# Out-projection in four PSUM pairs, with its first two weight blocks interleaved: a two-layer recurrent decoder step on one core

## The chip, the cores and the metric

The kernel runs on one core of one Trainium2 chip. The metric is the device time of that core in microseconds; lower is better. Engines are named as in the profile: PE is TensorE (PEld its weight loads), DVE is VectorE, ACT is ScalarE, POOL is GpSimd, SP is SyncE, which only issues weight loads here.

## The reference, cut to what matters

Two layers, each a half-weighted SwiGLU block, a mixer of three branches with an out-projection, and a second SwiGLU block, over 544 tokens (512 of a prompt, 32 of samples) and 1024 features:

```
x = x + 0.5 * swiglu(rmsnorm(x, norm_ffn1), w_ffn1_in, w_ffn1_out)
xn = rmsnorm(x, norm_mix)
merged = gm[0] * y_ml + gm[1] * y_gla + gm[2] * y_lru     # three branches of xn
x = x + merged @ w_out                                    # the out-projection
x = x + 0.5 * swiglu(rmsnorm(x, norm_ffn2), w_ffn2_in, w_ffn2_out)
```

The change touches `merged @ w_out`, how it follows the last branch (`y_lru`: a short convolution, two 128x128 block gates, a linear recurrence, an elementwise product), and the sum of squares that the norm after it needs.

## The kernel before, in words

All activations stay in SBUF, features on the 128 partitions: `x` is 8 feature tiles of 128 x 544. Every fp32 product is made as three fp32r products: an operand is split into a high part (ACT rounds it to fp32r) and a low part (DVE subtracts the high part from the original), and PE adds high x high, low x high and high x low in PSUM (`three_pass`). A feature tile of output is 8 k-steps (one for each input tile) of 3 products x 2 halves of 272 tokens, 48 matmuls in all (`tile`).

**Weights** come in blocks of 128 x 2048 (two output tiles), numbered through the program. Block n lies in slot n % 2 of three two-slot buffers: `stage` (raw, loaded by SP), `wh` (high part: `split_hi`, ACT, L969) and `wl` (low part: `split_lo`, DVE, L1449). SP loads a slot of `stage` when the low part of its former block is done; `split_hi` waits for the load and for the last tile that read that slot of `wh`; PE waits in `block_ready` for the low part.

**PSUM** is eight banks: two pairs named `stream_a` and `stream_b` (`pair[0]`, `pair[1]`) for projection tiles, and four banks named `mix` (`Q`) for everything else of the mixer: attention scores, states, the LRU gates. The first blocks of an FFN use all four pairs in turn through the list `four = (pair[0], pair[1], Q[:, 2:4], Q[:, 0:2])`. Tiles are numbered through the program too. PE counts `tile_done`, DVE counts `tile_free` when it has read a tile. A tile by default waits until the tile two before it is freed (`tile_free >= t + 1`).

**The order of the work** is written out by hand: each engine has one program, and semaphores with counted values join them. There is no planner. Loops over heads, blocks and layers are hardware loops or unrolled Python.

**The stage around the change**, for each layer:

- LRU: four pairs of feature tiles (`lru_pair` on PE, ACT, DVE). Before the first pair DVE ends the last GLA head (`merge_head`), signals `heads_done`, and clears the 3 leading columns of `lxp` (L2239); then comes `conv(0)`, whose end (`l_xc`) PE awaits before the first block gates (L909). At the end of a pair DVE takes the branch gate tiles (L1440), and `merge(v)` (L2185 to L2189, five instructions) makes the tile `mh`, `ml` of the merged activations and counts `m_ready`. For the last pair both merges stand at its end, and then `split(4)`, the low part of the second out-projection block.
- Out-projection: 4 blocks of 2 tiles, in a hardware loop over 2 x 2 blocks. PE makes both tiles of a block, in `stream_a` and `stream_b`. In the even block of the loop the k-steps 0 to 5 of both tiles come first, and then 6 and 7 of both, because the activations of k = 6 and 7 are those of the last LRU pair: k = 6 waits for `m_ready` 7 of the layer, k = 7 for `m_ready` 8.
- DVE's side of it: `clear_acc` (restart of a chain of semaphore counts, memset of the sum of squares `acc`, L1475), and then for each tile `residual` (L1469, adds the PSUM tile to `x` and frees it) and `prepare` (L1455, the low part of the activations for the FFN, and L1464, which adds the squares to `acc`); after each two tiles `split_lo` of the block two further on (L1449).
- ACT's side: for each tile, once it is freed, the high part of the new activations (L973) and the squares (L1014); after each two tiles `split_hi` of the block two further on (L969). Ahead of its first tile it issues four small stores (L1407).

The next FFN's first tile follows directly, and needs all eight prepared tiles by its last k-step.

Of the kernel before, what the change touches and what calls it, by code (L numbers as in the profile page):

```python
# [27 lines left out]
P = 128  # L28
D = 1024
KT = D // P  # L30
# [41 lines left out]
OUT_BLOCKS, OUT_TILES = KT // 2, KT  # L72
BLK_MIX = FFN_BLOCKS
BLK_OUT = BLK_MIX + MIX_BLOCKS
BLK_FFN2 = BLK_OUT + OUT_BLOCKS
LAYER_BLOCKS = BLK_FFN2 + FFN_BLOCKS
TILE_MIX = FFN_TILES
TILE_OUT = TILE_MIX + MIX_TILES
TILE_FFN2 = TILE_OUT + OUT_TILES
LAYER_TILES = TILE_FFN2 + FFN_TILES  # L80
# [18 lines left out]
class Chain:  # L99
# [22 lines left out]
    def link(self, ins):  # L122
        self.n += 1
        ins.then_inc(self.sem, 1)
        self.eng.wait_ge(self.sem, self.n)
# [5 lines left out]
def trunk(nc, x_T, w_up1, w_down1, w_mix, w_gates, w_o, w_up2, w_down2, vec, b_if, w_lr2, w_ra, w_ri, consts, level_masks,  # L131
          m0, c0, n0, s0, h0, conv0, o_y, o_pc, o_pm, o_ps, o_ph, o_pconv,
          o_sc, o_sn, o_sm, o_ss, o_sh, o_sconv, rows_dram):
    with ExitStack() as ctx:
# [7 lines left out]
        x = sb("x", [P, KT, N])  # L142
# [3 lines left out]
        wh = sb("wh", [P, 2, W_SLOT], F32R)  # L146
        wl = sb("wl", [P, 2, W_SLOT], F32R)
# [6 lines left out]
        acc = sb("acc", [P, N])  # L154
# [78 lines left out]
        mh = sb("mh", [P, KT, N], F32R, lru)  # L233
        ml = sb("ml", [P, KT, N], F32R, lru)
# [18 lines left out]
        pair = [psum("stream_a", [P, 2, 512]), psum("stream_b", [P, 2, 512])]  # L253
# [65 lines left out]
        m_ready = sem("m_ready")  # L319
# [14 lines left out]
        def halves(ap):  # L334

            return ap.rearrange("p (a b) -> p a b", a=2)

        def banks(p):
            return p[:, :, 0:HALF]
# [132 lines left out]
        def _(pe):  # L472
# [7 lines left out]
            def block_ready(n):  # L480
                pe.wait_ge(split_done, n + 3)

            def tile(t, slot, k_tiles, width, col, act=(xh, xl), weights=(wh, wl), late=None, fresh=None,
                     count=1, ks=None, low=None, out=None, free=None):

                p = pair[slot] if out is None else out
                ks = ks or range(k_tiles)
                if ks[0] == 0:  # L490
                    pe.wait_ge(tile_free, t + 1 if free is None else free)
                for k in ks:
                    if late and k >= k_tiles - 2:
                        late(k_tiles - 1 - k)
                    if low is not None:
                        pe.wait_ge(low, k + 1)
                    if fresh is not None:
                        pe.wait_ge(acc_ready, fresh - (k_tiles - 1 - k))
                    c0_ = k * width + col
                    mm = three_pass(lambda h: p[:, h, 0:HALF],  # L500
                                    [lambda h, w=w: w[:, c0_:c0_ + P] for w in weights],
                                    [lambda h, a=a: a[:, k, h * HALF:(h + 1) * HALF] for a in act],
                                    k == 0, k == k_tiles - 1)
                if ks[-1] == k_tiles - 1:
                    mm.then_inc(tile_done, count)
# [390 lines left out]
            def lru_pair(L, i, j2):  # L896
# [19 lines left out]
                gates(1)  # L916
                pair_block(n + 2, t + 4, s0_)

            for L in range(DEPTH):
                ffn(L, 0, 0, 2 * L, L * (3 * KT) + KT, 3 * L)  # L920
                gate_block(L)
                mlstm_head(L, 0, first=True)
                with pe.Fori(1, HEADS) as i:
                    mlstm_head(L, i)
                gla_head(L, 0, first=True)
                with pe.Fori(1, HEADS - 1) as i:
                    gla_head(L, i)
                gla_head(L, HEADS - 1, last=True)
                with pe.Fori(0, KT // 4) as i:
                    lru_pair(L, i, 0)  # L930
                    lru_pair(L, i, 1)
                with pe.Fori(0, OUT_BLOCKS // 2) as i:
                    for j in range(2):
                        n = L * LAYER_BLOCKS + i * 2 + (BLK_OUT + j)
                        t = L * LAYER_TILES + i * 4 + (TILE_OUT + 2 * j)
                        block_ready(n)

                        for ks in (range(KT - 2), range(KT - 2, KT)) if j == 0 else (range(KT),):
                            for e in range(2):
                                tile(t + e, e, KT, 2 * P, e * P, act=(mh, ml), weights=(wh[:, j], wl[:, j]), ks=ks,  # L940
                                     late=lambda left: pe.wait_ge(m_ready, L * KT + (KT - left)))
                ffn(L, BLK_FFN2, TILE_FFN2, 2 * L + 1, L * (3 * KT) + 3 * KT, 3 * L + 2)
            pe.wait_ge(acc_ready, DEPTH * 3 * KT + KT)
            norm_squares().then_inc(norm_sum, 1)
# [482 lines left out]
        def _(dve):  # L1427
            chain = Chain(dve, dve_chain, init_done)
            link = chain.link
# [34 lines left out]
                tt_(acc[:], acc[:], sq[:], ALU.add).then_inc(acc_ready, 1)  # L1464
                dve.wait_ge(acc_ready, n_sq + 1)

            def residual(t, slot, m, scale):
                tile_ready(t)
                stt(halves(x[:, m, :]), banks(pair[slot]), scale, halves(x[:, m, :]),  # L1469
                    ALU.mult, ALU.add).then_inc(tile_free, 1)  # L1470
                dve.wait_ge(tile_free, t + 3)

            def clear_acc():
                chain.restart()
                link(dve.memset(acc[:], 0.0))  # L1475
# [635 lines left out]
            def lru_pair(L, i, j2, before):  # L2111
# [55 lines left out]
                def split(b):  # L2167

                    split_lo(n + b, (3 * j2 + b) % 2, 2 * D)
# [12 lines left out]
                def merge(v):  # L2182

                    dve.wait_ge(l_act, pr * 4 + (3 + v))
                    link(tt_(hseq[:, v, :], hseq[:, v, :], lyg[:, v, :], ALU.mult))  # L2185
                    link(tt_(br[:, v], br[:, v], hseq[:, v, :], ALU.mult))
                    link(tt_(br[:, v], br[:, v], merged[:, at(v), :], ALU.add))
                    link(dve.tensor_copy(mh[:, at(v), :], br[:, v]))
                    tt_(ml[:, at(v), :], br[:, v], mh[:, at(v), :].bitcast(F32), ALU.subtract).then_inc(m_ready, 1)  # L2189
                    dve.wait_ge(m_ready, pr * 2 + (v + 1))  # L2190
# [9 lines left out]
                take(t + 5, 1, br[:, 1])  # L2200
                if last:
                    merge(0)
                    merge(1)
                else:
                    lru_x(L, i + j2, 1 - j2, 0)
                split(4)
                return merge

            def mix(L):
                dve.memset(t8[:], 0.0).then_inc(tile_free, 1)  # L2210
                dve.wait_ge(tile_free, L * LAYER_TILES + (TILE_MIX + 3))
                tile_ready(L * LAYER_TILES + (TILE_MIX + 1))
                dve.tensor_copy(halves(raw[0:80]), banks(pair[1])[0:80]).then_inc(tile_free, 1)
                dve.wait_ge(tile_free, L * LAYER_TILES + (TILE_MIX + 4))
                chain.restart()
                link(dve.memset(val[:, :, DV:DV + 1], 1.0))
                link(dve.memset(val[:, NC, 0:DV], 0.0))
                link(dve.memset(Kf[:], 0.0))
                link(dve.memset(Qm[:], 0.0))
                reciprocal_norm(L * 3 + 1)  # L2220
                link(dve.reciprocal(rstdT[:], sdT[:]))
                gate_rows(L)
                dve.wait_ge(rows_ready, L + 1)
                mlstm_head(L, 0, first=True)
                chain.hold()
                with dve.Fori(1, HEADS) as i:
                    mlstm_head(L, i)
                gla_head(L, 0, first=True)
                chain.hold()
                with dve.Fori(1, HEADS - 1) as i:  # L2230
                    gla_head(L, i)
                chain.hold()
                gla_head(L, HEADS - 1, last=True)
                chain.restart()
                lru_x(L, 0, 0, 0)
                invert_root(L * (2 * HEADS) + (2 * HEADS - 1))
                merge_head(HEADS - 1, False, heads_done)
                dve.wait_ge(heads_done, L + 1)
                link(dve.memset(lxp[:, :, 0:3], 0.0))  # L2239
                merge = None  # L2240
                for i in range(KT // 4):
                    for j2 in range(2):
                        merge = lru_pair(L, i, j2, merge)
                dve.memset(t8[:], 0.0).then_inc(lru_done, 1)
                dve.wait_ge(lru_done, L + 2)
                clear_acc()
                with dve.Fori(0, OUT_BLOCKS // 2) as i:
                    chain.restart()
                    for j in range(2):
                        for e in range(2):  # L2250
                            m = i * 4 + (2 * j + e)
                            residual(L * LAYER_TILES + TILE_OUT + m, e, m, 1.0)
                            prepare(m, L * V_COLS + V_FFN2 + m, L * (3 * KT) + 2 * KT + m)
                        split_lo(L * LAYER_BLOCKS + i * 2 + (BLK_OUT + 2 + j), j, 2 * D)

                dve.wait_ge(state_stored, L * (16 * STORES) + 16 * STORES)
# [133 lines left out]
```

## Time and profile before

| | |
|---|---|
| three runs | 3016.58 us median (3016.06 to 3016.85) |
| the profiled execution's own time | 3016.17 us |
| its span, first to last instruction | 3014.0 us |
| mean granted TensorE clock | 0.997 |
| PE busy | 2953.7 us, 98% of the span, 24960 matmuls |
| DVE busy | 2272.4 us, 75% |
| ACT busy | 1340.8 us, 44% |
| DMA | 96 GB/s over the span |

The 2.2 us between the span and the time lie before the first and after the last recorded instruction. A row of a timeline is: start in us, length in us, engine, line, operation, output<-inputs, shapes, count, and in brackets the idle time before it with what ended it. PE's matmuls overlap: a row x2 of 0.41 us is followed by the next one 0.25 us later, so a k-step (three such rows) takes 0.75 us. The rows shown for PE are mostly the first of a k-step, the one from `mh,wh`.

### The profile page before, as it was taken

The numbers are of one execution on the slowest core, as the hardware profiler recorded it, in microseconds if no ns is written. First come the engines' busy times: TensorE is split into PE (matmuls) and PEld (weight loads), VectorE is DVE, ScalarE is ACT, GpSimd is POOL, SyncE is SP. The second block draws the span as 40 slices with busy tenths as digits, with TensorE's granted clock in tenths as the row PEclk, the third lists the DMA queues.
The fourth block names the chain that finished last, engine by engine and source line by source line (L and its number), as shares of the span: only waits on it lengthen the run. The fifth ranks groups of instructions, "written<-read, shape, count | busy, mean of one in ns | idle before, by whom it ended". The sixth has DMA issues, their size and how long they took to land.

```text
span 3014.0 us, 59955 instructions
## 1 busy us (share of the span) xinstructions
PE 2953.7 (98%) x24960; PEld 2904.6 (96%) x24960; DVE 2272.4 (75%) x3371; ACT 1340.8 (44%) x1733; POOL 12.9 (0%) x36
## 2 busy tenths in 40 slices
PE   8999999999999999999999999999999999999998
PEld 8999999999999999999999999999999999999997
DVE  8685777778788878585785857776878888695766
ACT  5463533334335655363553635333334466453543
POOL 1000000000000000000000000000000000000000
PEclk9999999999999999999999999999999999999999
DMA  3222332323222222232322323233222222222322
GB/s 131 104 98 91 98 109 97 131 96 112 99 89 94 80 83 85 94 103 84 104 78 98 106 97 98 95 127 122 94 93 96 94 91 91 86 78 91 112 84 72
DMA packets 60151, 292.73 MB, mean 97 GB/s; under 512 B 9385, under 2 KB 12265, under 8 KB 32073
## 3 DMA queue, kind: packets, MB, share of 16 engines
q1 hardware_dynamic: 45344, 241.43, 23.7%
q10 hardware_dynamic: 13984, 48.48, 4.4%
q8 instruction: 115, 1.88, 0.2%
q0 software_dynamic: 656, 0.52, 0.1%
q14 instruction: 52, 0.42, 0.0%
HBM read 268.90 MB, written 21.50 MB: 96 GB/s over the span
## 4 chain that ended last, share of the span: by engine, by line
PE 85%; DVE 9%; ACT 3%; issue 1%; DMA 1%; DVEq 0%; ACTq 0%; POOL 0%; POOLq 0%
PE stream_b L477 23%; PE stream_a L477 23%; PE mix L546 11%; PE stream_b L546 6%; PE stream_a L546 5%; PE stream_a L624 5%; PE mix L477 3%; DVE wl L1449 1%; PE mix L909 1%; PE stream_b L630 1%; PE mix L745 1%; PE mix L685 1%; DVE wl L1528 1%; PE mix L829 1%; PE mix L666 1%
## 5 line engine op out<-in xcount | busy, mean ns | idle before, releaser
L1449 DVE TENSOR_TENSOR wl<-stage,wh 128x2048 fp32r<-128x2048 f32 (+1 forms) x148 | 332.7, 2248 | 91.2 <-ACT wh L969 67.0
L969 ACT ACTIVATE wh<-stage 128x2048 fp32r<-128x2048 f32 (+1 forms) x134 | 252.1, 1882 | 318.6 <-PE stream_b L477 221.7
L477 PE MATMUL stream_a<-xh,wh 128*128 128x272 f32 x1280 | 271.0, 293 | 15.6 <-DVE xl L1455 13.2
L477 PE MATMUL stream_b<-xh,wh 128*128 128x272 f32 x1280 | 276.1, 297 | 0.0
L477 PE MATMUL stream_a<-xl,wh 128*128 128x272 f32 x1280 | 265.5, 289 | 0.0
L477 PE MATMUL stream_a<-xh,wl 128*128 128x272 f32 x1280 | 264.9, 288 | 0.0
L477 PE MATMUL stream_b<-xl,wh 128*128 128x272 f32 x1280 | 264.9, 288 | 0.0
L477 PE MATMUL stream_b<-xh,wl 128*128 128x272 f32 x1280 | 264.2, 288 | 0.0
L477 PEld LDWEIGHTS stream_a<-xh,wh 128*128 128x128 f32 x1280 | 202.6, 189 | 18.6 <-DVE wl L1449 13.1
L477 PEld LDWEIGHTS stream_b<-xh,wh 128*128 128x128 f32 x1280 | 201.8, 188 | 7.3 <-issue 3.3
L477 PEld LDWEIGHTS stream_a<-xh,wl 128*128 128x128 f32 x1280 | 201.9, 189 | 0.0
L477 PEld LDWEIGHTS stream_b<-xh,wl 128*128 128x128 f32 x1280 | 201.0, 188 | 0.0
L477 PEld LDWEIGHTS stream_a<-xl,wh 128*128 128x128 f32 x1280 | 200.8, 190 | 0.0
L477 PEld LDWEIGHTS stream_b<-xl,wh 128*128 128x128 f32 x1280 | 200.2, 189 | 0.0
L1028 ACT ACTIVATE wh<-wsum 128x512 fp32r<-128x512 f32 x144 | 90.6, 629 | 212.8 <-DVE wsum L1510 144.8
L1469 DVE SCALAR_TENSOR_TENSOR x<-stream_b,x 128x544 f32<-128x544 f32 (+1 forms) x56 | 40.6, 725 | 178.1 <-PE stream_b L477 176.5
L546 PE MATMUL mix<-th,wh 128*128 128x272 f32 x576 | 167.0, 290 | 3.1 <-ACT sg L1057 3.1
L546 PE MATMUL mix<-tl,wh 128*128 128x272 f32 x576 | 167.0, 290 | 0.0
L546 PE MATMUL mix<-th,wl 128*128 128x272 f32 x576 | 165.7, 288 | 0.0
L1028 ACT ACTIVATE wh<-stage 128x512 fp32r<-128x512 f32 x216 | 133.9, 625 | 39.2 <-PE stream_a L546 18.7
L477 PE MATMUL stream_a<-hh,wh 128*128 128x272 f32 x704 | 146.0, 289 | 0.0
L477 PE MATMUL stream_b<-hh,wh 128*128 128x272 f32 x704 | 146.0, 289 | 0.0
(435 smaller groups left out, 8598.1 us busy)
## 6 DMA issues: line engine op xcount, KB each, us to landing
stage<-in_w_mix SPq DMA_DIRECT2D x88, 1024.0 KB, 4.9
stage<-in_w_up SPq DMA_DIRECT2D x87, 1024.0 KB, 4.9
stage<-in_w_down SPq DMA_DIRECT2D x16, 1024.0 KB, 5.0
stage<-in_w_down SPq DMA_DIRECT2D x32, 512.0 KB, 4.5
stage<-in_w_down SPq DMA_DIRECT2D x16, 768.0 KB, 4.4
CS<-in_c ACTq DMA_DIRECT2D x8, 1024.0 KB, 4.8
out_o_sc<-CS ACTq DMA_DIRECT2D x8, 1024.0 KB
CS<-in_s ACTq DMA_DIRECT2D x8, 1024.0 KB, 4.9
```

What stands on the lines that cost most here:

```text
L477: mm = [pe.matmul(out(h), a(h), b(h), start=f, stop=z) for h in range(2)]
L546: mm = pe.matmul(bank, w[:, q, k, :], moving[x_](k), start=f, stop=z, skip_group_check=onto)
L624: mm = pe.matmul(out, a[:, k, tok], b[:, j, k * DV:(k + 1) * DV], start=f, stop=z)
L630: mm = pe.matmul(pair[1][:, 0, 0:DV], both[:, k * 2 * NS:k * 2 * NS + P], b[:, j, k * DV:(k + 1) * DV], start=f, stop=z)
L666: mm = pe.matmul(Q[g * NS:(g + 1) * NS, b_, 0:DV], Qm[:, s_ * NS:(s_ + 1) * NS], CS[:, s_, :], start=s_ < 4, stop=s_ >= 4)
L685: mm = pe.matmul(Q[:, b_ + h, 0:HALF], ones[:], src[:, h * HALF:(h + 1) * HALF], start=True, stop=True)
L745: mm = pe.matmul(Q[:, v, sl], here, wS[:, sl], start=True, stop=c == 0)
L829: mm = pe.matmul(Q[g * G:(g + 1) * G, 1 + r // 4, o:o + G], lhs[:, k0:k0 + G], rhs[:, k0:k0 + G], start=True, stop=True)
L969: act.activation(wh[:, slot, 0:width], stage[:, slot, 0:width], ACT.Copy).then_inc(hi_done, 1)
L1028: act.activation(wqh[:, q], src, ACT.Copy).then_inc(done, 1)
L1449: tt_(wl[:, slot, 0:width], stage[:, slot, 0:width], wh[:, slot, 0:width].bitcast(F32), ALU.subtract).then_inc(split_done, 1)
L1469: stt(halves(x[:, m, :]), banks(pair[slot]), scale, halves(x[:, m, :]), ALU.mult, ALU.add).then_inc(tile_free, 1)
```

## The change

- A new function `out_projection` on PE replaces the hardware loop. Block i of a layer writes its two tiles to `four[2 * (i % 2)]` and the one after it: even blocks in `stream_a` and `stream_b`, odd ones in the two halves of `mix`. A tile of an odd block waits until the tile four before it is freed (`free=m - 1`), a tile of an even block until the tile two before it is (`free=m + 1`).
- The order on PE: block 0, k 0 to 5, both tiles; block 1, k 0 to 3, both; block 0, k 6 and 7, both; block 1, k 4 to 7, both; then blocks 2 and 3, each tile in one piece. Before the first tile of block 1 it also waits until ACT has read the last LRU gates out of `mix` (`l_sig`). The 8 tiles are unrolled.
- DVE's `residual` reads the tile from the same place.
- In the last LRU pair `split(4)` stands between the two merges instead of after them.
- `acc` is cleared before the first LRU pair, behind the clearing of `lxp`, and no longer between the LRU and the first residual.

```diff
+            def out_projection(L):
+                n = L * LAYER_BLOCKS + BLK_OUT
+                t = L * LAYER_TILES + TILE_OUT
+                def steps(i, ks):
+                    j = i % 2
+                    for e in range(2):
+                        m = t + 2 * i + e
+                        tile(m, e, KT, 2 * P, e * P, act=(mh, ml), weights=(wh[:, j], wl[:, j]), ks=ks,
+                             out=four[2 * j + e], free=m - 1 if j else m + 1,
+                             late=lambda left: pe.wait_ge(m_ready, L * KT + (KT - left)))
+                block_ready(n)
+                steps(0, range(KT - 2))
+                block_ready(n + 1)
+                pe.wait_ge(l_sig, L * KT + (KT + 1))
+                steps(1, range(KT // 2))
+                steps(0, range(KT - 2, KT))
+                steps(1, range(KT // 2, KT))
+                for i in range(2, OUT_BLOCKS):
+                    block_ready(n + i)
+                    steps(i, range(KT))
...
-                with pe.Fori(0, OUT_BLOCKS // 2) as i:
-                    for j in range(2):
-                        n = L * LAYER_BLOCKS + i * 2 + (BLK_OUT + j)
-                        t = L * LAYER_TILES + i * 4 + (TILE_OUT + 2 * j)
-                        block_ready(n)
-                        for ks in (range(KT - 2), range(KT - 2, KT)) if j == 0 else (range(KT),):
-                            for e in range(2):
-                                tile(t + e, e, KT, 2 * P, e * P, act=(mh, ml), weights=(wh[:, j], wl[:, j]), ks=ks,
-                                     late=lambda left: pe.wait_ge(m_ready, L * KT + (KT - left)))
+                out_projection(L)
...
-            def residual(t, slot, m, scale):
+            def residual(t, slot, m, scale, out=None):
                 tile_ready(t)
-                stt(halves(x[:, m, :]), banks(pair[slot]), scale, halves(x[:, m, :]),
+                stt(halves(x[:, m, :]), banks(pair[slot] if out is None else out), scale, halves(x[:, m, :]),
...
                 if last:
                     merge(0)
+                    split(4)
                     merge(1)
                 else:
                     lru_x(L, i + j2, 1 - j2, 0)
-                split(4)
+                    split(4)
...
                 link(dve.memset(lxp[:, :, 0:3], 0.0))
+                link(dve.memset(acc[:], 0.0))
                 merge = None
...
-                clear_acc()
...
-                            residual(L * LAYER_TILES + TILE_OUT + m, e, m, 1.0)
+                            residual(L * LAYER_TILES + TILE_OUT + m, e, m, 1.0, out=four[2 * j + e])
```

## Rows read from the trace of the kernel before

**Rows 1.** The page: busy time by engine

```profile
PE 2953.7 (98%) x24960; PEld 2904.6 (96%) x24960; DVE 2272.4 (75%) x3371; ACT 1340.8 (44%) x1733; POOL 12.9 (0%) x36
```

**Rows 2.** The waits of PE: us in total, times, longest

```profile
PE stream_a L477 <- DVE x L1469: 3.8, 2, 1.9
...
PE stream_a L477 <- DVE ml L2189: 1.9, 2, 0.9
```

**Rows 3.** The timeline of PE, out-projection of the first layer

```profile
1082.77 0.41 PE L477 MATMUL stream_a<-mh,wh 128*128 128x272 f32 x2
...
1093.62 0.53 PE L477 MATMUL stream_a<-mh,wh 128*128 128x272 f32 x2 [0.94 <-DVE ml L2189]
...
1098.05 0.52 PE L477 MATMUL stream_a<-mh,wh 128*128 128x272 f32 x2 [1.91 <-DVE x L1469]
1098.91 0.41 PE L477 MATMUL stream_a<-mh,wh 128*128 128x272 f32 x2
...
1110.18 0.41 PE L477 MATMUL stream_a<-mh,wh 128*128 128x272 f32 x2
...
1134.24 0.41 PE L477 MATMUL stream_a<-xh,wh 128*128 128x272 f32 x2
```

**Rows 4.** The timeline of DVE, same stretch, from the last pair's first merge

```profile
1086.56 0.72 DVE L2185 TENSOR_TENSOR hseq<-hseq,lyg 128x544 f32<-128x544 f32 x1 [0.20 <-ACT br L1339]
...
1090.08 0.72 DVE L2185 TENSOR_TENSOR hseq<-hseq,lyg 128x544 f32<-128x544 f32 x1
...
1093.60 2.29 DVE L1449 TENSOR_TENSOR wl<-stage,wh 128x2048 fp32r<-128x2048 f32 x1
...
1096.27 0.51 DVE L1475 MEMSET acc<- 128x544 f32 x1 [0.36 <-DVE t L2244]
1097.27 0.72 DVE L1469 SCALAR_TENSOR_TENSOR x<-stream_a,x 128x544 f32 x1 [0.49 <-DVE acc L1475]
...
1100.98 0.72 DVE L1469 SCALAR_TENSOR_TENSOR x<-stream_b,x 128x544 f32 x1 [0.26 <-DVE acc L1464]
...
1105.09 2.29 DVE L1449 TENSOR_TENSOR wl<-stage,wh 128x2048 fp32r<-128x2048 f32 x1 [0.79 <-ACT wh L969]
1107.30 0.72 DVE L1469 SCALAR_TENSOR_TENSOR x<-stream_a,x 128x544 f32 x1
...
1110.84 0.72 DVE L1469 SCALAR_TENSOR_TENSOR x<-stream_b,x 128x544 f32 x1 [0.25 <-DVE acc L1464]
...
1134.57 0.72 DVE L1469 SCALAR_TENSOR_TENSOR x<-stream_b,x 128x544 f32 x1 [0.40 <-PE stream_b L477]
```

**Rows 5.** The timeline of PE, out-projection of the second layer

```profile
2572.31 0.41 PE L477 MATMUL stream_a<-mh,wh 128*128 128x272 f32 x2
...
2587.58 0.52 PE L477 MATMUL stream_a<-mh,wh 128*128 128x272 f32 x2 [1.92 <-DVE x L1469]
...
2592.22 0.41 PE L477 MATMUL stream_a<-mh,wh 128*128 128x272 f32 x2
...
2625.29 0.41 PE L477 MATMUL stream_a<-xh,wh 128*128 128x272 f32 x2
```

**Rows 6.** Windows: stretch, length; busy PE, PEld, DVE, ACT, POOL; PEclk, DMA, GB/s

```profile
1098.00:1101.40 3.40, 3.35 (x26) 3.35 (x27) 1.84 (x3) 1.30 (x2) 0.00 (x0) 1.00 0.83 312
2588.20:2591.40 3.20, 3.20 (x17) 3.20 (x16) 2.15 (x3) 1.07 (x2) 0.00 (x0) 0.51 0.74 274
1147.20:1159.20 12.00, 12.00 (x98) 12.00 (x97) 11.65 (x14) 3.29 (x4) 0.00 (x0) 1.00 0.26 89
```

**Rows 7.** The timeline of DVE, end of the first convolution, both LRUs

```profile
941.17 0.25 DVE L2136 SCALAR_TENSOR_TENSOR xc<-lxs,vectors,xc 128x32 f32<-128x32 f32 x1
...
2430.49 0.25 DVE L2136 SCALAR_TENSOR_TENSOR xc<-lxs,vectors,xc 128x32 f32<-128x32 f32 x1
```

**Rows 8.** The timeline of PE, the first block gates of both LRUs

```profile
941.47 1.19 PE L909 MATMUL mix<-xc,wra 128*128 128x272 f32 x4 [1.12 <-DVE xc L2136]
...
2431.28 1.16 PE L909 MATMUL mix<-xc,wra 128*128 128x272 f32 x4 [1.61 <-DMA wri<-in_w_ri]
```

## The prediction, made before the changed kernel was run

> **What bounds the kernel.** The page comes first: PE is busy for 98% of the span [rows 1], so a change pays only where PE stands still, or where it runs slowly. The list of PE's waits says where it does so in this stage: on `x` of L1469 (PSUM not yet freed) and on `ml` of L2189 (the last merged tile not yet made), once each per layer [rows 2]. The timeline of PE then shows them in place. The out-projection of the first layer runs from 1082.77 to 1134.24, 51.47 us, with gaps of 0.94 and 1.91 us; from 1110.18 on it has none, and its last 32 k-steps take 24.06 us, 0.752 us each [rows 3]. All 64 k-steps would take 48.12 us, so 3.35 us are lost there: the two gaps, and what each costs at its edges (the k-step after a gap takes 0.86 us instead of 0.75, [rows 3]). The second layer takes 52.98 us [rows 5]. Its gap is the same, but behind it the granted clock is 0.51, the lower level of 1.2 GHz, for about 3.2 us [rows 6]; the four k-steps from 2587.58 to 2592.22 take 4.64 us [rows 5], where four k-steps with an edge take 3.12 us at full pace. That is 1.52 us for one spell at the low clock.
>
> The DVE timeline says why the second gap is there: the low part of block 1 ends at 1095.89, then come the memset of `acc` and the first residual, which frees `stream_a` at 1097.99 [rows 4]. Both gaps have an obvious cure, and the change makes it. The question is what comes next.
>
> **The new order, step by step, first layer.** I start from PE at 1082.77 and from DVE's first merge at 1086.56, which nothing in the change moves against each other.
>
> 1. Block 0, k 0 to 5, both tiles: 12 k-steps, 9.02 us, to 1091.79.
> 2. Block 1 needs its low part. DVE now makes it behind the first merge: 1090.08 plus 2.29 us is 1092.37 [rows 4]. PE starts 0.06 us behind a releaser (residual ends 1097.99, PE 1098.05 [rows 3, 4]): 1092.43, a gap of 0.64, plus 0.11 for the edge. Eight k-steps: 1098.56. The waits for `mix` and for PSUM of four tiles ago cost nothing: ACT has read the gates before the last branch tiles are even multiplied.
> 3. The second merge takes 3.52 us as before (1090.08 to 1093.60, [rows 4]) and ends near 1095.8, so block 0's k 6 and 7 do not wait: tile 0 is done at 1100.06, tile 1 at 1101.57. The gap on `ml` is gone, and so is the one on `x`.
> 4. Block 1's k 4 to 7: tile 2 done at 1104.58, tile 3 at 1107.58.
> 5. Block 2 needs its low part, and tile 2 freed. Here the chain through DVE and ACT rules. A tile's end reaches DVE after 0.33 us (1134.24 to 1134.57, [rows 3, 4]), so the first residual starts at 1100.39, 3.12 us later than now, although DVE is free from about 1096. Residual to residual is 3.54 us (1107.30 to 1110.84): 1103.93. ACT makes the high part of block 2 only behind the squares of tile 1, in program order, and then DVE the low part: 4.11 us from the second residual to `split_lo` (1100.98 to 1105.09), 6.32 us to the third residual (1100.98 to 1107.30) [rows 4]. So the low part starts at 1108.04, and the third residual runs from 1110.25 to 1110.97. PE restarts at 1111.03. It was ready at 1107.58: **a new gap of 3.45 us**, plus 0.11.
> 6. Blocks 2 and 3 take 24.06 us without a wait: the later residuals and low parts keep the present spacing, and a block of two tiles (12.03 us) is longer than DVE's round for one (1097.27 to 1107.30, 10.03 us [rows 4]). The stage ends at 1135.20.
>
> So the stage takes 52.43 us instead of 51.47: **+0.96 us**. In short, tile 0 is done at 1100.06 instead of 1094.48 (1093.62 and a k-step of 0.86), because eight k-steps of block 1 are put ahead of its end, and its residual starts everything that block 2 needs. The time is moved from two gaps into one. The FFN behind it sees all its inputs shifted by the same amount.
>
> **The memset ahead of the LRU.** 0.51 us [rows 4] and 0.04 for its link is 0.55 us on DVE ahead of the first convolution. In the first layer PE waits for that convolution: it ends at 941.42, PE starts at 941.47 [rows 7, 8], so all of it counts, +0.55 us. In the second layer the convolution ends at 2430.74, but PE starts at 2431.28, released by the load of `wri` [rows 7, 8]; 0.48 us are covered by the transfer, +0.07 us. If the transfer were sooner, it would be 0.55 there too; if DVE's link costs as much as behind a small memset, some 0.2 us more each. What the removal of `clear_acc` gives is already in step 5: nothing, since DVE stands idle there anyway. Together +0.6 us (0 to 1.5).
>
> **The clock.** What a gap of 3.45 us does to the clock no row shows, for the longest in the stage now is 1.9 us. Of the two of these, one was followed by the low level (0.51) and one was not (1.00) [rows 6]. A gap nearly twice as long I take to be followed by it, in both layers, at the price of the one spell in the trace, 1.52 us. The ends: nothing, and twice this (a spell that lasts twice as long), 3.04 us.
>
> The Trainium skill (TensorE: Matmul & The Clock Gate, HAM oscillation) says that waits between bursts of matmuls put PE back to the low level each time. By that rule both layers pay, by the trace alone one in two would. Its section on psum-queue depth-cycling speaks against the change in another way: cycling through PSUM banks makes PE pause between groups and the clock swing. The FFN's first blocks here already cycle through all four pairs, and the clock stays at 1.00 [rows 6], so I give that no price.
>
> **The sum**, against the profiled execution's own 3016.17 us:
>
> - first layer: +0.96 (stage), +1.52 (clock), +0.55 (memset) = +3.03
> - second layer: 52.43 + 1.52 instead of 52.98 = +0.97, and +0.07 = +1.04
>
> Together +4.1 us: **3020.3 us**. The profiled execution is 0.4 us below the median of 3016.58, which is within the spread of the three runs. Changes below about 0.2% (6.0 us) can't be told from none here. So this is a change that takes away the two waits it aims at and does not move the measured time. The unrolled code for PE I cost at nothing: the instructions are the same ones, and where the loop turns now (1110.18) there is no gap, so nothing is won by losing the loop either; up to 0.5 us each way per layer.
>
> **Rivals.**
>
> - *Same gap, clock not lowered, or in one layer only.* The sum is then +1.1 us (3017.2) with no spell, since the second layer loses the one it has now, and +2.6 us (3018.8) with one. For it: the 1.91 us gap of the first layer, which passed at 1.00 [rows 6]. Same verdict.
> - *Slower: the clock stays low.* If the gap before block 2 costs more than one spell, by 0.475 us for each low us (1.52 over 3.2), the 0.2% is passed when each layer pays over 2.5 us, that is 5.2 us of work at the low level. With two spells in each layer the time is 3016.17 + 1.1 + 4 x 1.52 = 3023.3. Against it: the one spell in the trace ended by itself with PE at full work. It decides in block 2's first tile.
> - *Faster: no new gap.* If block 2's low part and its PSUM were there at 1107.58, the stage would take 48.12 + 0.64 + 0.11 = 48.87 us, 2.60 less in the first layer and 4.11 less in the second; with the memsets 3010.1 us. Against it stands step 5: it would need the low part of block 2 about 2.8 us sooner, and ACT and DVE have their order written out, squares and residual of tile 1 first.
> - *It doesn't do what it says.* The first wait could stay if block 1's low part still came behind both merges; the diff moves it by one line, and nothing else holds it (its high part is ready before the first merge ends). I give this nothing of its own.
>
> **Chances.** Gap moved, clock lowered in both layers 0.45; the same with one spell or none 0.37; clock low for longer, or another loss over 6 us, 0.13; no new gap 0.05. This makes faster 0.04 (a faint part of the last case stays within 0.2%), same 0.83, slower 0.13. The range reaches down to the case of no spell (3017.2) with the memset (0.6) and the code (0.5) at their lower ends, 3016.0, and up to the long-spell case, 3023.2.
>
> **What would show it.** In PE's waits the entry for `ml` goes, and one on `wl` or `x` before the first k-step of block 2, near 1111, comes in with 3 to 3.5 us. A gap of about 0.6 us stands before block 1, on `wl`. DVE stands idle for 3 to 4 us ahead of the first residual. The last PE gap on `xc` at the start of the first LRU grows from 1.12 to about 1.7 us. The granted clock drops behind the long gap in both layers. The stage takes 52.4 us without, and 53.9 us with a spell. I am wrong if block 2 starts without a wait, if its wait is under 2 us, or if the clock is low for more than 5 us.

## The result, and the profile after

The changed kernel takes 3021.16 us (median of 20 runs, 3019.16 to 3022.77); the kernel before, run beside it, takes 3016.70 us (20 runs, 3015.59 to 3020.76). The ratio is 1.0014 with a 95% interval of 1.0008 to 1.0020: 4.5 us slower. That is small, and still a slowdown that the interval sets apart from none, though it lies within the 0.2% that the prediction called no change. The forecast was 3020.3 us. The profiled execution took 3022.11 us, with a span of 3020.3 us and a mean granted clock of 0.996.

The lines of `kernel.py` have moved: `residual` is L1484 now (it was L1469), `split_lo` L1464 (L1449), the two lines of `prepare` L1470 and L1479, the end of the convolution L2151. The waits of PE in the changed kernel (us in total, times, longest), to be read against [rows 2]:

```profile
PE stream_a L477 <- DVE x L1484: 6.9, 2, 3.4
...
PE mix L909 <- DVE xc L2151: 3.6, 2, 1.8
...
PE mix L477 <- DVE wl L1464: 1.0, 2, 0.5
```

The entry for `ml` is gone, the one on `x` has grown from 3.8 to 6.9 us, and a short one on `wl` is new. PE's timeline of the first layer's stage shows where, against [rows 3]:

```profile
1083.51 0.41 PE L477 MATMUL stream_a<-mh,wh 128*128 128x272 f32 x2
...
1093.15 0.52 PE L477 MATMUL mix<-mh,wh 128*128 128x272 f32 x2 [0.48 <-DVE wl L1464]
...
1111.86 0.79 PE L477 MATMUL stream_a<-mh,wh 128*128 128x272 f32 x2 [3.44 <-DVE x L1484]
1113.35 0.66 PE L477 MATMUL stream_a<-mh,wh 128*128 128x272 f32 x2
1114.71 0.66 PE L477 MATMUL stream_a<-mh,wh 128*128 128x272 f32 x2
1116.07 0.66 PE L477 MATMUL stream_a<-mh,wh 128*128 128x272 f32 x2
...
1138.54 0.41 PE L477 MATMUL stream_a<-xh,wh 128*128 128x272 f32 x2
```

One gap of 3.44 us stands before block 2, and behind it the k-steps are 1.36 to 1.49 us apart instead of 0.75. The DVE timeline of the same stretch shows the chain that ends the gap, against [rows 4]:

```profile
1090.80 2.29 DVE L1464 TENSOR_TENSOR wl<-stage,wh 128x2048 fp32r<-128x2048 f32 x1
...
1101.07 0.72 DVE L1484 SCALAR_TENSOR_TENSOR x<-stream_a,x 128x544 f32 x1 [4.45 <-PE stream_a L477]
...
1104.68 0.72 DVE L1484 SCALAR_TENSOR_TENSOR x<-stream_b,x 128x544 f32 x1 [0.25 <-DVE acc L1479]
...
1108.79 2.29 DVE L1464 TENSOR_TENSOR wl<-stage,wh 128x2048 fp32r<-128x2048 f32 x1 [0.79 <-ACT wh L984]
1110.99 0.72 DVE L1484 SCALAR_TENSOR_TENSOR x<-mix,x 128x544 f32 x1
```

DVE now waits 4.45 us for tile 0. From there its spacing is close to what it was before: 3.61 us to the second residual (3.71 and 3.54 in [rows 4]) and 4.11 from there to the low part, as before. The third residual ends at 1111.71, with PE starting 0.15 us later. The memset of `acc` in its new place, first layer:

```profile
937.62 0.51 DVE L2256 MEMSET acc<- 128x544 f32 x1 [0.18 <-DVE lxp L2255]
938.34 0.18 DVE L2140 COPY lxs<-cv 128x24 f32<-128x24 f32 x1 [0.21 <-DVE acc L2256]
...
952.90 0.06 DVE L2169 MEMSET tt<- 128x1 f32 x1
952.99 0.72 DVE L2170 TENSOR_TENSOR ii<-ii,tt 128x544 f32<-128x544 f32 x1
```

The start of both LRUs on PE, against [rows 8]:

```profile
942.22 1.18 PE L909 MATMUL mix<-xc,wra 128*128 128x272 f32 x4 [1.79 <-DVE xc L2151]
...
2434.95 1.99 PE L909 MATMUL mix<-xc,wra 128*128 128x272 f32 x4 [1.81 <-DVE xc L2151]
2436.73 2.01 PE L909 MATMUL mix<-xc,wri 128*128 128x272 f32 x4
```

The gap is 0.7 us longer in the first layer. In the second layer it is 0.2 us longer, and now DVE ends it and not the load; the four matmuls behind it take 1.99 us there and 1.18 us in the first layer. The windows behind the gaps (columns as in [rows 6]) show the clock that goes with it:

```profile
1111.80:1117.10 5.30, 5.24 (x23) 5.27 (x24) 2.83 (x4) 2.90 (x5) 0.00 (x0) 0.50 0.57 201
2606.00:2609.00 3.00, 2.94 (x13) 2.98 (x14) 1.69 (x3) 1.29 (x2) 0.00 (x0) 0.50 0.75 289
...
2436.00:2437.00 1.00, 1.00 (x4) 0.77 (x3) 0.97 (x2) 0.00 (x0) 0.00 (x0) 0.50 0.07 16
...
1111.00:1117.40 6.40, 5.54 (x24) 5.57 (x25) 3.84 (x7) 3.20 (x5) 0.00 (x0) 0.50 0.47 166
2606.06:2609.20 3.14, 3.14 (x14) 3.14 (x15) 1.89 (x3) 1.29 (x2) 0.00 (x0) 0.50 0.76 292
```

The granted clock is 0.50, that is 1.2 GHz, in all three places. The last two windows say for how long: in the first layer's stage PE worked 5.5 us at the low level, in the second layer's 3.1 us. The account of the 6.3 us between the two spans, from PE's timelines (all in us):

| | before | after | difference |
|---|---|---|---|
| start of the stage, first layer | 1082.77 | 1083.51 | +0.74 |
| stage, first layer | 51.47 | 55.03 | +3.56 |
| end of it to the gates of the second LRU | 1297.04 | 1296.41 | -0.63 |
| those gates to the stage, second layer | 141.03 | 142.75 | +1.72 |
| stage, second layer | 52.98 | 53.92 | +0.94 |

Of the 1.72 us of the fourth row 1.45 are low clock: the same stretch takes 141.3 us in the nine kernels below whose second LRU starts at the full clock. The other 0.27 us stand in all of these, where PE starts the gates right behind the convolution and not 0.5 us later, as in [rows 7, 8].

### The profile page after: what moved, and what is told of

Same layout as the page of the kernel before. It is cut to its first block, busy times and chain, and to the rows that moved or that the text cites. A ratio compares the mean times of both kernels' runs of the same rounds, so it can differ in the third digit from the quotient of the medians.

```text
span 3020.3 us, 59923 instructions
## 1 busy us (share of the span) xinstructions
PE 2957.6 (98%) x24960; PEld 2908.1 (96%) x24960; DVE 2272.2 (75%) x3371; ACT 1340.9 (44%) x1733; POOL 12.9 (0%) x36
## 4 chain that ended last, share of the span: by engine, by line
PE 85%; DVE 9%; ACT 3%; issue 2%; DMA 1%; DVEq 0%; ACTq 0%; POOL 0%; POOLq 0%
PE stream_b L477 23%; PE stream_a L477 22%; PE mix L546 11%; PE stream_b L546 6%; PE stream_a L546 5%; PE stream_a L624 5%; PE mix L477 4%; DVE wl L1464 1%; PE mix L909 1%; PE stream_b L630 1%; PE mix L745 1%; PE mix L685 1%; ACT wh L984 1%; DVE wl L1543 1%; PE mix L829 1%
## 5 line engine op out<-in xcount | busy, mean ns | idle before, releaser
L1464 DVE TENSOR_TENSOR wl<-stage,wh 128x2048 fp32r<-128x2048 f32 (+1 forms) x148 | 332.7, 2248 | 86.4 <-ACT wh L984 62.2
L1484 DVE SCALAR_TENSOR_TENSOR x<-stream_b,x 128x544 f32<-128x544 f32 (+1 forms) x52 | 37.7, 725 | 179.5 <-PE stream_b L477 178.7
```

The lines of the kernel that those rows point to most:

```text
L1464: tt_(wl[:, slot, 0:width], stage[:, slot, 0:width], wh[:, slot, 0:width].bitcast(F32), ALU.subtract).then_inc(split_done, 1)
L1484: stt(halves(x[:, m, :]), banks(pair[slot] if out is None else out), scale, halves(x[:, m, :]), ALU.mult, ALU.add).then_inc(tile_free, 1)
```

## The experiments

All ran beside the kernel before, whose median in the three groups was 3017.28 us (the first four below), 3016.79 us (the next four) and 3016.32 us (the last two). That median moved by 1 us between groups, so a difference of less than that between two kernels of different groups says little. The theory in all: tile 0 ends late because block 1's k-steps stand ahead of it, and everything block 2 needs hangs on that tile's residual. Each diff is against the changed kernel. Where a time missed the range expected for it, that is said.

**Clearing the sum in its old place.**

```diff
-                link(dve.memset(acc[:], 0.0))
...
+                clear_acc()
                 with dve.Fori(0, OUT_BLOCKS // 2) as i:
```

> The changed kernel with the sum of squares cleared where it was, between the LRU and the first residual. My theory (DVE stands idle for 4.4 us ahead of the first residual of the changed kernel, and is awaited by PE at the start of the first LRU): PE's first gap on xc goes back from 1.80 to about 1.1 us, the gap before block 2 stays at 3.44 us, and the time falls by 0.7 us in the first layer and 0.2 in the second, to about 3020.3 us. Rival (the memset counts wherever it stands, since residuals are late): the gap before block 2 grows by about 1 us, and the time stays at 3021 or rises.

3019.64 us, ratio 1.0008 (0.9999 to 1.0017). The two gaps on `xc` are 1.11 and 1.12 us, and the ones before block 2 are 3.42 and 3.41 us, unchanged. So the memset costs its time at the start of the LRU and nothing behind it. The gap in the second layer lost 0.7 us and not the 0.2 foreseen: it was 1.12 us with no load named. The load that ended this gap in the kernel before is named in no other profile here. In this profile the second 3.41 us gap was not followed by the low clock, and that stage took 52.49 us; the first one was, and took 55.14 us.

**Four k-steps of block 1 ahead, and twelve,** instead of eight. The diff is that of the first; the second has 6 in place of 2.

```diff
-                steps(1, range(KT // 2))
+                steps(1, range(2))
                 steps(0, range(KT - 2, KT))
-                steps(1, range(KT // 2, KT))
+                steps(1, range(2, KT))
```

> The changed kernel with only k 0 and 1 of block 1's two tiles (4 k-steps, not 8) ahead of the end of block 0. My theory (the gap before block 2 is the lateness of tile 0's end, handed on through residual, squares, high part and low part): the gap before block 2 shrinks by 3.0 us to 0.4-0.5, the stage takes 49.4 us, and the low-clock spells behind the gap go, so 6.0 us and some 3 to 5 more come off: 3010 to 3012.5 us. Rival (DVE and ACT are simply too slow for the four tiles, whatever PE's order): the gap stays above 3 us and the time at 3021.

> The changed kernel with k 0 to 5 of block 1's two tiles (12 k-steps, not 8) ahead of the end of block 0. My theory: the gap before block 2 grows by the 3.0 us of four k-steps to 6.4 us, the stage to 55.4 us without low clock, the time to 3027 or a few us above where the clock stays low for longer behind the longer gap. Rival (the chain is bound by DVE and ACT themselves): the gap stays at 3.4 us and the time at 3021.

With four, 3012.87 us, ratio 0.9985 (0.9976 to 0.9994); with twelve, 3027.76 us, ratio 1.0035 (1.0021 to 1.0049). The rows of PE before block 2, first layer, of the one with four and of the one with twelve:

```profile
1111.42 0.49 PE L477 MATMUL stream_a<-mh,wh 128*128 128x272 f32 x2 [0.72 <-DVE x L1484]
```

```profile
1115.76 0.79 PE L477 MATMUL stream_a<-mh,wh 128*128 128x272 f32 x2 [6.43 <-DVE x L1484]
```

Gaps of 0.7, 3.4 and 6.4 us for 4, 8 and 12 k-steps: 3.0 us for four of them, the 4 x 0.752 us that they take, between 8 and 12, and 2.7 us between 4 and 8. In the second layer the gaps are 0.6, 3.4 and 6.4 us. The stages of the one with four took 49.8 and 49.7 us, 0.3 to 0.4 more than worked out, and its time is 0.4 us above the expected range. The rival is refuted: the gap follows PE's order, with the work of DVE and ACT the same.

**The four PSUM pairs alone.**

```diff
                 steps(0, range(KT - 2))
+                steps(0, range(KT - 2, KT))
                 block_ready(n + 1)
                 pe.wait_ge(l_sig, L * KT + (KT + 1))
-                steps(1, range(KT // 2))
-                steps(0, range(KT - 2, KT))
-                steps(1, range(KT // 2, KT))
+                steps(1, range(KT))
...
                     merge(0)
-                    split(4)
                     merge(1)
+                    split(4)
...
-                link(dve.memset(acc[:], 0.0))
...
+                clear_acc()
```

> The kernel before with the four PSUM pairs alone: block 0 in full, then block 1 in the mix banks, no interleaving, the low part of block 1 behind both merges and the sum cleared where it was. My theory: the gap of 0.94 us on the last merge stays, the gap on the first residual goes, block 2's low part is there in time since tiles 0 and 1 end as early as before; the stage takes 49.3 us instead of 51.5, and the time falls below the kernel before by 4.3 us and what its low-clock spells cost, to 3010 to 3012.5. Rival (the new PSUM order only moves the wait, as in the change): a gap of 2 us or more before block 2, and the time at 3016 or above.

3011.05 us, ratio 0.9979 (0.9970 to 0.9988): faster than the kernel before by 6 us, and than the change by 10. The windows of its two stages:

```profile
1082.67:1132.18 49.51, 48.57 (x387) 48.22 (x385) 34.49 (x45) 20.56 (x23) 0.00 (x0) 1.00 0.30 106
2569.80:2619.20 49.40, 48.47 (x386) 48.22 (x385) 34.49 (x45) 20.58 (x23) 0.00 (x0) 1.00 0.30 105
```

The only gap is the 0.94 us on the last merge, and the clock is 1.00 throughout. One part of the change, by itself, takes away the larger of the two waits and brings no new one. This kernel has PE's loop unrolled too, so the 6 us are those of both; but 5.5 of them stand in the two stages (51.47 and 52.98 us before), where the gap on `x` and a spell of low clock are gone, and the kernel before has no gap where its loop turns [rows 3].

**The wait for the tile four before, in all blocks.**

```diff
-                             out=four[2 * j + e], free=m - 1 if j else m + 1,
+                             out=four[2 * j + e], free=m - 1 if i else m + 1,
```

> The changed kernel with the even blocks waiting, as the odd ones do, for the tile four before (free = m - 1 for blocks 1 to 3), not for the tile two before. My theory (behind the wait on the freed tile stands the low part of block 2, which is ready only 0.64 us sooner): the gap before block 2 shrinks from 3.44 to 2.8 us and is put down to wl; 1.3 us less in all, about 3020 us, a little less where the clock falls less often. Rival (the conservative wait on the tile two before is what makes the gap): the gap goes, the stage takes 49 us, and the time is 3012 us or less.

3019.11 us, ratio 1.0009 (1.0000 to 1.0018). PE before block 2, first layer:

```profile
1111.19 0.82 PE L477 MATMUL stream_a<-mh,wh 128*128 128x272 f32 x2 [2.70 <-DVE wl L1464]
```

The wait for the tile two before was the last of two, by 0.7 us; the low part of block 2 stands right behind it. Both gaps of 2.7 us were followed by the low clock.

**High and low part ahead of the second tile.** Beside the wait above:

```diff
                         for e in range(2):
                             squares(t + e, i * 4 + 2 * j + e, L * V_COLS + i * 4 + (V_FFN2 + 2 * j + e))
-                        split_hi(L * (LAYER_BLOCKS // 2) + i + (BLK_OUT // 2 + 1), j, t + 1, 2 * D)
+                            if e == j == 0:
+                                split_hi(L * (LAYER_BLOCKS // 2) + i + (BLK_OUT // 2 + 1), j, t + 1, 2 * D)
+                        if j:
+                            split_hi(L * (LAYER_BLOCKS // 2) + i + (BLK_OUT // 2 + 1), j, t + 1, 2 * D)
```

and the same for `split_lo` on DVE.

> The changed kernel with e5's wait, and the high and low part of blocks 2 and 4 made after the first of each two tiles (ACT: ahead of the squares of tile 1; DVE: ahead of the residual of tile 1). My theory (the hand-written order on ACT and DVE holds block 2 back): the low part of block 2 is there at about the time PE is ready, so the gap before block 2 goes, a gap of about 0.9 us on the low part of block 3 comes, the stage takes 49.9 us, and with fewer low-clock spells the time is 3011.5 to 3014 us. Rival (the transfer or the engines' rates hold block 2 back, not their order): the gap stays at 2.8 us and the time near 3020.

3011.99 us, ratio 0.9987 (0.9978 to 0.9996), stages of 49.64 and 49.59 us. The gap before block 2 is gone, and the one before block 3 came:

```profile
1121.61 0.52 PE L477 MATMUL mix<-mh,wh 128*128 128x272 f32 x2 [0.51 <-DVE wl L1467]
```

It is 0.5 us where 0.9 were worked out. So, given a late tile 0, it was the order written on ACT and DVE that held block 2 back: either cure works, an earlier tile or an earlier split.

**The low part of block 1 behind both merges,** with the interleaving kept:

```diff
                     merge(0)
-                    split(4)
                     merge(1)
+                    split(4)
```

> The changed kernel with the low part of block 1 behind both merges again, all else as changed. My theory: the gap before block 1 grows by the 3.5 us of a merge, to 4.0 us; tile 0 ends 3.5 us later, so the gap before block 2 stays at 3.4 us and adds to it; the stage takes 56 us without low clock and the time is 3028 to 3032 us. Rival (the gap before block 2 has slack to give back): the second gap shrinks by as much as the first grows, and the time stays at 3021.

3032.79 us, ratio 1.0054 (1.0040 to 1.0068), gaps of 4.01 and 3.42 us in the first layer, 4.00 and 3.40 in the second. It is slower by 11.6 us than the change (median to median of different groups) and 0.8 us above the expected range; 7.0 us of it are the gaps. All four gaps were followed by the low clock, and the stages took 59.07 and 59.72 us. The interleaving needs the low part moved: without the move its first gap alone is longer than both gaps of the kernel before. The second gap gave nothing back.

**The gap filled.** 24 matmuls whose result is overwritten, while PE waits:

```diff
                 steps(1, range(KT // 2, KT))
+                pe.wait_ge(tile_free, t + 3)
+                for k in range(4):
+                    three_pass(lambda h: pair[0][:, h, 0:HALF],
+                               [lambda h, w=w: w[:, k, 0:P] for w in (mh, ml)],
+                               [lambda h, a=a: a[:, k, h * HALF:(h + 1) * HALF] for a in (mh, ml)], k == 0, k == 3)
```

> The changed kernel with 24 extra matmuls (128x128 by 272, from mh and ml into stream_a once tile 0 has been read; overwritten afterwards) on PE in the gap before block 2, 3.0 of its 3.44 us. They change nothing in what is computed. If the gap is what lowers the clock: no spell at the low clock behind the gap in either layer, each stage takes 52.4 to 52.5 us, and the time falls by the price of the spells, 2.6 and 1.5 us in the profile of the changed kernel, to 3017 to 3019 us, though PE does more work. Rival (the clock falls on its own, or for the transfers then under way): spells as before, and the time stays at 3021 or rises by what the extra matmuls delay.

3020.29 us, ratio 1.0011 (1.0002 to 1.0020). In the profile the part on the clock came out; its windows at the same places, and the whole stage:

```profile
1111.80:1117.10 5.30, 5.25 (x42) 5.28 (x43) 2.83 (x4) 2.91 (x5) 0.00 (x0) 1.00 0.54 198
2606.00:2609.00 3.00, 3.00 (x24) 3.00 (x25) 1.79 (x3) 1.30 (x2) 0.00 (x0) 1.00 0.81 289
1083.47:1135.99 52.52, 51.59 (x411) 51.19 (x410) 33.94 (x44) 20.56 (x23) 0.00 (x0) 1.00 0.27 99
```

At the full clock PE did 42 matmuls in the 5.3 us where the changed kernel did 23, DVE, ACT and the transfers doing much the same (DMA share 0.54 against 0.57, and 0.81 against 0.75). The stages took 52.52 and 52.45 us: the spells of the changed kernel had cost 2.5 and 1.5 us. The time fell by only 0.9 us, not by the 2 to 4 expected, and the two intervals overlap, so a gain in the total is not shown. In this one profile 2.4 us went between the two stages (1298.8 us from the first one's end to the second LRU's gates; 1295.9 to 1297.0 in the other eleven profiles). Two long gaps at L829 of the GLA heads, put down to issue, take 1.9 us there; the changed kernel has no long one in that stretch. Another 1.0 us went behind the second stage (389.7 us to the end, against 388.7; the kernel with the low part behind both merges has 389.7 as well). Whether the added instructions cause the gaps, or they vary by themselves, stays open.

**What the runs point to:** four k-steps ahead, the wait for the tile four before, the sum cleared in its old place (their three diffs above together).

> The changed kernel with four k-steps of block 1 ahead of block 0's end (as e2), the wait for the tile four before (as e5), and the sum cleared behind the LRU (as e1). My theory: the gaps are 1.1 us at the start of the LRU, 0.5 before block 1, and at most 0.1 before block 2; the stage takes 48.9 to 49.1 us in both layers with no low-clock spell; the time is about 1 us below e4's, 3009 to 3011 us, and below the kernel before by 6 us or more. Rival (the clearing of the sum, back in its old place, delays the first residual, which is now wanted early): a gap of 0.5 us or more before block 2, and the time at e4's 3011 or above.

3008.66 us (3007.66 to 3009.14), 0.3 us below the expected range, ratio 0.9973 (0.9963 to 0.9983), stages of 49.05 and 48.95 us, with one gap in each, shown here for the first layer:

```profile
1091.65 0.52 PE L477 MATMUL mix<-mh,wh 128*128 128x272 f32 x2 [0.48 <-DVE wl L1464]
```

It is faster than the kernel before by 7.7 us, and than the change by some 12 us (different groups).

**The four pairs alone with that wait** (`free=m - 1 if i else m + 1` beside the diff of the four pairs):

> e4 (four PSUM pairs alone, no interleaving) with the wait for the tile four before. My theory: e4 has no recorded gap before block 2, so nothing is left to win there but 0.1 us: stage 49.3 to 49.5 us, the time equal to e4's within 0.5 us, near 3011. Rival (the conservative wait costs e4 its edge): 1 us less than e4.

3010.39 us, ratio 0.9979 (0.9970 to 0.9988), the same ratio as without that wait, and stages of 49.34 us in both layers, 0.1 to 0.2 us less than without it. In the same group the combined kernel is 1.7 us faster, more than the 0.7 us of its two stages.

## Why the prediction was right

The mechanism of the stage held in every step: two gaps became one longer one. That the time came so near is in part luck. The medians differ by 4.5 us where the forecast had 4.1, but in the profiled executions, from whose parts the sum was made, the spans differ by 6.3 us.

- **The stage's steps 1 to 5** held to 0.1 us. The gap before block 1 was forecast at 0.64 us; it is 0.64 from start to start with the k-step taken off, and 0.48 as recorded. The gap before block 2 was forecast at 3.45 us; it is recorded as 3.44 and 3.41, but on the forecast's own measure, start to start, it is 3.61. The step that was short is PE's start behind its releaser, 0.06 us worked out and 0.15 measured. The stage without low clock took 52.52 and 52.45 us (gap filled) and 52.49 us (sum in its old place, second layer) against 52.43. The runs with 4, 8 and 12 k-steps show the cause: it is the late end of tile 0.
- **The removal of `clear_acc`** gives nothing, as step 5 had it: putting it back left the gap at 3.4 us, since DVE stands idle for 4.45 us there.
- **The memset ahead of the LRU** was mis-sized: 0.55 us for the first layer, 0.7 measured. DVE's row for it reads 0.51 us with 0.18 us idle before it, not the 0.04 taken for its link: the dearer case that the range allowed for. Why it is dearer is not shown; another memset chained in the same way (L2169, 0.06 us) is followed by the next row after 0.03 us. In the second layer the gap grew by 0.2 us, not 0.07, and against the kernel with the sum cleared late it is 0.7 us longer, as in the first: the cover that the forecast took from the load of `wri` was there in one profile only.
- **The clock term** was right in kind and mis-sized. The forecast took one spell of 1.52 us per stage; the profile has 2.5 and 1.5 us. It had no spell at the start of the LRU, where the memset makes the gaps 1.8 us long (1.1 and 1.6 before); one came in the second layer and cost 1.45 us. So the profiled execution is 6 us above the one before, and the medians only 4.5. Since one execution of each kernel was traced, it stays likely and not shown that the difference between the two figures is spells that other executions do not have.
- **The forecast's own sign of being wrong**, a clock that is low for more than 5 us, came true in the first layer: PE worked 5.5 us at the low level there. The rival "the clock stays low" was thus half real: it wanted over 2.5 us, or 5.2 us of work at the low level, in each layer, and had 2.5 us in the first and 1.5 us in the second. The rival "no new gap" is refuted by the gap, and its time is reached by kernels that take away the gap's cause.
- **"Does not move the measured time"** is too strong: with 20 runs of each kernel the 4.5 us can be told from none.
- **Two small slips in the sums** change nothing above: without a spell the sum is +1.03 us and with one +2.55 (3018.7, not 3018.8), and the lower end of the range takes the 0.5 us for the code once, though it was given for each layer.

The Trainium skill (TensorE: Matmul & The Clock Gate, HAM oscillation) says that waits between bursts put PE back to the low level each time, which it tells of a kernel that waits for DMA. The filled gap bears out that the wait is what lowers the clock: it stayed at 1.00 in both layers. "Each time" does not hold for these gaps: one of the six of 3.4 us passed at 1.00. The Trainium skill's section on psum-queue depth-cycling (TensorE: Matmul & The Clock Gate) puts the swing of the clock down to short pauses between groups of matmuls. The kernel with the four pairs alone cycles through all banks with no recorded pause between tiles but the 0.94 us on the merge, and its clock is 1.00, so the cycling alone does not do it.

## What to carry to other kernels

When waits are removed by putting later work ahead, follow what hangs on the work that is pushed back: here eight k-steps filled most of two gaps of 2.85 us in sum and delayed the tile whose residual starts the whole next round, and more than all of it came back as one longer gap. Take the smallest part of a change first: the extra PSUM buffers alone removed the larger wait. Interleaving added 1.7 us to that only in the kernel with half as many k-steps, the wait for the tile four before and the sum cleared late. And put a small piece of work where its engine is idle and nobody waits for it: the memset cost nothing in front of a DVE that waits, and 0.7 us in front of one that PE waits for.

## What the runs showed of the hardware

The longer a gap of PE, the more often the low clock came behind it. Counted over the profiles of the kernels above: of the nine gaps of 1.1 us at the start of the LRU none was followed by the low clock, of the 14 gaps of 1.8 us there 5 were, of the two of 1.9 us in the kernel before one, of the two of 2.7 us both, of the six of 3.4 us five, and of the two of 4.0 and the two of 6.4 us all. Gaps of the same length can differ, so a single profile says little on whether a gap will have a spell. Filling 3.0 of 3.4 us with matmuls whose result nobody reads kept the clock at 1.00 in both layers, with much the same transfers running.

The clock need not fall within the gap. It was still 1.00 for 1.00 us after PE had started again behind a 3.40 us gap (first two rows: low part behind both merges, second layer), and it was low for 3.2 us before PE started again at 1115.76 behind the 6.43 us gap (third row: twelve k-steps ahead):

```profile
2615.57:2616.57 1.00, 1.00 (x8) 1.00 (x9) 0.00 (x0) 0.91 (x2) 0.00 (x0) 1.00 0.29 49
2617.00:2620.00 3.00, 3.00 (x15) 3.00 (x14) 1.73 (x3) 0.79 (x2) 0.00 (x0) 0.50 0.71 295
...
1112.60:1119.20 6.60, 3.44 (x15) 3.47 (x16) 5.07 (x5) 1.35 (x3) 0.00 (x0) 0.50 0.44 150
```

So the row right behind a gap may still look fast, and what a spell costs goes by the time that PE works at the low level, not by the length of the gap. Where that time was 3.1 to 3.7 us the spell cost 1.4 to 1.7 us; where it was 5.5 us, in the first layer of the changed kernel and of the one with the sum in its old place, it cost 2.5 and 2.6. The stages with twelve k-steps ahead took 57.1 and 57.2 us, 1.7 us above the 55.4 forecast without low clock, though their gaps are nearly twice those of the changed kernel.
